# Shift adds of the routed tokens on GpSimd, and the router's softmax ahead of the expert loop

### What does this kernel compute?

```python
def _moe(h, m, P):
    B, T, D = h.shape
    xf = h.reshape(B * T, D)                      # (640, 1024)
    logits = jnp.einsum('nd,de->ne', xf, P['router'][m], preferred_element_type=jnp.float32)
    probs = jax.nn.softmax(logits, axis=-1)
    top_p, top_i = lax.top_k(probs, TOP_K)
    top_p = top_p / jnp.sum(top_p, axis=-1, keepdims=True)
    gates = jnp.sum(jax.nn.one_hot(top_i, N_EXPERTS, dtype=jnp.float32) * top_p[..., None], axis=1)
    y = jnp.zeros_like(xf)
    for e in range(N_EXPERTS):
        y = y + gates[:, e:e + 1].astype(xf.dtype) * _swiglu(
            xf, P['moe_w_gate'][m, e], P['moe_w_up'][m, e], P['moe_w_down'][m, e])
    return y.reshape(B, T, D)

# h = _rmsnorm(x, g) * (1 + scf) + sf : the shift sf is added to each token row
```

### What does the change do?

The five shift adds go from VectorE to GpSimd, where they all stand ahead of the scatters. The softmax with the weights of each token goes from behind the expert loop to the routing: the maximum and the subtraction stand ahead of the comparisons, the exponential of ScalarE behind its scaling of `htok`, and the rest behind the one-hot rows. One product of 320 columns with a repeated 64-column mask becomes five of 64 columns.

```diff
--- before.py
+++ after.py
@@ -738,6 +738,10 @@
 
             pool.wait_ge(late_rows_done, PAIRS_BEFORE[1] + len(ADA_PAIRS[1]))
             nc.gpsimd.tensor_copy(router32, router_w[:]).then_inc(router_ready, 1)
+            for t in range(TT):
+                pool.wait_ge(shift_row_ready, 2)
+                pool.wait_ge(htok_scaled, t + 1)
+                nc.gpsimd.tensor_tensor(htok[:, t, :], htok[:, t, :], shift_row[t // (TT - 1)], ALU.add).then_inc(htok_ready, 1)
             pool.wait_ge(rows_ready, 1)
             pool.wait_ge(zero_rows, 16 * 2 * XTILES)
             for t in range(TT):
@@ -1069,6 +1073,8 @@
                 act.wait_ge(main_done, MAIN[("htok", t)] + 1)
                 o = 1024 * (MAIN[("htok", t)] % 3)
                 nc.scalar.activation(htok[:, t, :], ps[:, o:o + 1024], ACT.Copy, scale=token_rstd[:, t:t + 1]).then_inc(htok_scaled, 1)
+            act.wait_ge(lmax_ready, 1)
+            nc.scalar.activation(rt[:, 0], rt[:, 0], ACT.Exp).then_inc(lexp_ready, 1)
 
 
             def tr_hi(dst, bank, n, kn):
@@ -1128,9 +1134,6 @@
                 expert_hi(s, False)
             expert_hi(SLOTS - 1, True)
 
-
-            act.wait_ge(lmax_ready, 1)
-            nc.scalar.activation(rt[:, 0], rt[:, 0], ACT.Exp).then_inc(lexp_ready, 1)
 
             def last_square(t):
                 act.wait_ge(x_upd, 32 + t + 1)
@@ -1578,23 +1581,19 @@
             def flat(a):
                 return a.rearrange("p t e o -> p t (e o)")
 
-            shift_rows = [shift_row[t // (TT - 1)] for t in range(TT)]
-
-            def add_shift(t):
-                dve.wait_ge(htok_scaled, t + 1)
-                dve.wait_ge(shift_row_ready, 2)
-                nc.vector.tensor_tensor(htok[:, t, :], htok[:, t, :], shift_rows[t], ALU.add).then_inc(htok_ready, 1)
-
+            link(nc.vector.reduce_max(rv[:, 0], lg[:], AXX))
+            link(nc.vector.tensor_tensor(rt[:, 0], lg[:], rv[:, 0].unsqueeze(2).to_broadcast([P, TT, NE]), ALU.subtract))
+            nc.vector.drain().then_inc(lmax_ready, 1)
             link(nc.vector.tensor_tensor(cmp_a[:], by_o, by_e, ALU.is_gt))
             link(nc.vector.tensor_tensor(cmp_b[:], by_o, by_e, ALU.is_equal))
-            link(nc.vector.tensor_tensor(flat(cmp_b[:]), flat(cmp_b[:]), small[:, 0:64].unsqueeze(1).to_broadcast([P, TT, NE * NE]), ALU.mult))
+            for t in range(TT):
+                link(nc.vector.tensor_tensor(cmp_b[:, t], cmp_b[:, t], tri8, ALU.mult))
             link(nc.vector.tensor_tensor(flat(cmp_a[:]), flat(cmp_a[:]), flat(cmp_b[:]), ALU.add))
             link(nc.vector.reduce_sum(rt[:, 1], cmp_a[:], AXX))
             nc.vector.tensor_scalar(rt[:, 4], rt[:, 1], 2.0, None, ALU.is_lt).then_inc(sel_ready, 1)
             link(nc.vector.tensor_scalar(rt[:, 2], rt[:, 1], 0.0, None, ALU.is_equal))
             link(nc.vector.tensor_scalar(rt[:, 3], rt[:, 1], 1.0, None, ALU.is_equal))
 
-            add_shift(0)
             dve.wait_ge(aux_done, AUX[("rank",)] + 1)
             link(nc.vector.tensor_copy(rt[:, 7].rearrange("p t e -> p (t e)"), AUXP[:, TT * NE:2 * TT * NE]))
             for t in range(1, TT):
@@ -1629,8 +1628,19 @@
                 link(nc.vector.tensor_scalar(onehot[:, t], iota, rv[:, 1, t:t + 1], None, ALU.is_equal))
                 nc.vector.scalar_tensor_tensor(onehot[:, t], iota, rv[:, 2, t:t + 1], onehot[:, t],
                                                ALU.is_equal, ALU.add).then_inc(onehot_ready, 1)
-                if t + 1 < TT:
-                    add_shift(t + 1)
+
+            dve.wait_ge(lexp_ready, 1)
+            link(nc.vector.reduce_sum(rv[:, 3], rt[:, 0], AXX))
+            link(nc.vector.reciprocal(rv[:, 4], rv[:, 3]))
+            link(nc.vector.tensor_tensor(rt[:, 0], rt[:, 0], rv[:, 4].unsqueeze(2).to_broadcast([P, TT, NE]), ALU.mult))
+            for c in range(2):
+                link(nc.vector.tensor_tensor(rt[:, 6], rt[:, 2 + c], rt[:, 0], ALU.mult))
+                link(nc.vector.reduce_sum(rv[:, 5 + c], rt[:, 6], AXX))
+            link(nc.vector.tensor_tensor(rv[:, 7], rv[:, 5], rv[:, 6], ALU.add))
+            link(nc.vector.reciprocal(rv[:, 8], rv[:, 7]))
+            for c in range(2):
+                link(nc.vector.tensor_tensor(rv[:, 9 + c], rv[:, 5 + c], rv[:, 8], ALU.mult))
+
 
             def piece_lo(s, n):
 
@@ -1702,20 +1712,6 @@
             expert_lo(SLOTS - 1, True)
 
 
-            link(nc.vector.reduce_max(rv[:, 0], lg[:], AXX))
-            link(nc.vector.tensor_tensor(rt[:, 0], lg[:], rv[:, 0].unsqueeze(2).to_broadcast([P, TT, NE]), ALU.subtract))
-            nc.vector.drain().then_inc(lmax_ready, 1)
-            dve.wait_ge(lexp_ready, 1)
-            link(nc.vector.reduce_sum(rv[:, 3], rt[:, 0], AXX))
-            link(nc.vector.reciprocal(rv[:, 4], rv[:, 3]))
-            link(nc.vector.tensor_tensor(rt[:, 0], rt[:, 0], rv[:, 4].unsqueeze(2).to_broadcast([P, TT, NE]), ALU.mult))
-            for c in range(2):
-                link(nc.vector.tensor_tensor(rt[:, 6], rt[:, 2 + c], rt[:, 0], ALU.mult))
-                link(nc.vector.reduce_sum(rv[:, 5 + c], rt[:, 6], AXX))
-            link(nc.vector.tensor_tensor(rv[:, 7], rv[:, 5], rv[:, 6], ALU.add))
-            link(nc.vector.reciprocal(rv[:, 8], rv[:, 7]))
-            for c in range(2):
-                link(nc.vector.tensor_tensor(rv[:, 9 + c], rv[:, 5 + c], rv[:, 8], ALU.mult))
             for t in range(TT):
                 for c in range(2):
                     ins = nc.vector.tensor_scalar(weigh_by[:, t, c, :], ident[:], rv[:, 9 + c, t:t + 1], None, ALU.mult)
```

### What did one profiled run look like?

How to read it: one execution, slowest core, us unless ns; L and a number is a source line. 1 busy time by engine, 2 the same in 40 slices (tenths; PEclk the granted TensorE clock), 3 DMA queues, 4 the chain that set the end, 5 groups by cost and what they waited for, 6 DMA issues and landing times. The chain is left out here.

```text
span 2229.4 us, 32251 instructions
## 1 busy us (share of the span) xinstructions
PE 2120.5 (95%) x12409; PEld 1842.2 (83%) x12409; DVE 1347.6 (60%) x1448; ACT 1143.2 (51%) x1419; POOL 118.1 (5%) x142
## 2 busy tenths in 40 slices
PE   5999999999999999899989998999999999999996
PEld 2898567999999999788856787888888888888885
DVE  4426543543423443532743356998988898998884
ACT  3315553322212222421655336788877788777763
POOL 0030100000000000013010011000000000000001
PEclk8999999999999999999999999999999999999998
DMA  9210045346423212312004519999999999999964
GB/s 290 94 57 31 1 151 170 95 142 212 152 71 95 71 54 76 114 39 80 8 0 153 170 36 396 386 386 388 387 386 386 386 386 388 386 387 386 386 247 142
DMA packets 281711, 455.41 MB, mean 204 GB/s; under 512 B 12368, under 2 KB 160720, under 8 KB 281616
## 3 DMA queue, kind: packets, MB, share of 16 engines
q1 hardware_dynamic: 267040, 419.74, 53.5%
q0 software_dynamic: 7920, 28.84, 3.3%
q10 hardware_dynamic: 6656, 5.47, 0.8%
HBM read 426.07 MB, written 27.95 MB: 204 GB/s over the span
## 5 line engine op out<-in xcount | busy, mean ns | idle before, releaser
L1640 DVE TENSOR_TENSOR w_lo<-mraw,w_hi 128x1792 fp32r<-128x1792 f32 (+2 forms) x306 | 642.9, 2111 | 93.4 <-ACT w_hi L1083 92.3
L1083 ACT ACTIVATE w_hi<-mraw 128x1792 fp32r<-128x1792 f32 (+2 forms) x306 | 541.8, 1775 | 181.9 <-PE ps L2271 155.8
L1194 DVE TENSOR_TENSOR sub_lo<-zone,sub_hi 128x1024 fp32r<-128x1024 f32 (+2 forms) x118 | 135.7, 1152 | 305.2 <-ACT sub_hi L794 305.2
L2269 PE MATMUL ps<-w_hi,xs_lo 128*128 128x448 f32 (+1 forms) x816 | 311.1, 381 | 8.4 <-DVE w_lo L1640 7.7
L2271 PE MATMUL ps<-w_hi,xs_hi 128*128 128x448 f32 (+1 forms) x816 | 305.8, 375 | 0.0
L2270 PE MATMUL ps<-w_lo,xs_hi 128*128 128x448 f32 (+1 forms) x816 | 305.5, 374 | 0.0
L794 ACT ACTIVATE sub_hi<-zone 128x1024 fp32r<-128x1024 f32 (+2 forms) x118 | 115.5, 980 | 185.6 <-PE ps L1897 98.8
L2269 PEld LDWEIGHTS ps<-w_hi,xs_lo 128*128 128x128 f32 x816 | 153.6, 188 | 34.8 <-DVE w_lo L1640 15.7
L2271 PEld LDWEIGHTS ps<-w_hi,xs_hi 128*128 128x128 f32 x816 | 153.6, 188 | 19.8
L2270 PEld LDWEIGHTS ps<-w_lo,xs_hi 128*128 128x128 f32 x816 | 153.8, 189 | 18.5
L1368 DVE TENSOR_REDUCE stat<-ps 128x2 f32<-128x1536 f32 (+3 forms) x80 | 92.4, 1157 | 114.1 <-PE ps L1981 97.5
(11 more groups left out here) (285 smaller groups left out, 3552.4 us busy)
## 6 DMA issues: line engine op xcount, KB each, us to landing
mraw<-in_moe_w_down SPq DMA_DIRECT2D x68, 1024.0 KB, 13.6
mraw<-in_moe_w_gate SPq DMA_DIRECT2D x68, 896.0 KB, 13.0
mraw<-in_moe_w_up SPq DMA_DIRECT2D x68, 896.0 KB, 13.3
zone<-in_w_ada SPq DMA_DIRECT2D x48, 1024.0 KB, 5.9
mraw<-in_moe_w_gate SPq DMA_DIRECT2D x34, 1024.0 KB, 14.1
mraw<-in_moe_w_up SPq DMA_DIRECT2D x34, 1024.0 KB, 14.2
mraw<-in_moe_w_down SPq DMA_DIRECT2D x34, 768.0 KB, 13.3
zone<-in_w_in SPq DMA_DIRECT2D x14, 1024.0 KB, 5.4
```

Source lines behind the costliest of these rows:

```text
L1083: nc.scalar.activation(w_hi[:, n % SPLITS, a], mraw[:, n % MRING, a], ACT.Copy).then_inc(w_hi_ready, 1)
L1194: nc.vector.tensor_tensor(sub_of(LO, q), raw_w, sub_of(HI, q).bitcast(f32), ALU.subtract).then_inc(t_split, 1)
L1640: nc.vector.tensor_tensor(w_lo[:, n % SPLITS, a], mraw[:, n % MRING, a], w_hi[:, n % SPLITS, a].bitcast(f32), ALU.subtract).then_inc(w_spl ...
L2269: nc.tensor.matmul(out, a_lo, b_hi, start=start, stop=False)
```

### How long did it take before?

| | us |
|---|---|
| median of three runs | 2228.88 |
| lowest and highest | 2226.77, 2231.03 |
| the profiled execution's own time | 2231.03 |
| its span | 2229.4 |
| busy TensorE (matmul) | 2120.5 (95%) |
| busy VectorE | 1347.6 (60%) |
| busy ScalarE | 1143.2 (51%) |
| busy GpSimd | 118.1 (5%) |

### Faster or slower?

Change in run time: +0.51%.

The changed kernel takes 2241.96 us in the median of six runs (2234.83 to 2242.85), the kernel before 2229.17 us beside it (2226.77 to 2231.39). The ratio is 1.0051 with a 95% interval of 1.0036 to 1.0065: it is slower by about 11 us, and by 8 us at the lower end of the interval. (The ratios here are those on record, which are not the quotients of the two medians.) The profiled execution took 2239.68 us, its span is 2238.1 us, 8.7 us more than before.

What follows compares the result with a forecast made beforehand. The prediction took full DMA engines to bound the expert loop, which ends when a fixed number of bytes has moved. Start of loads 0, hole 0.5 and tail 0 gave 2228.88 + 0.5 = 2229.4 us, range 2226.0 to 2234.5 us.

Steps and rivals of the forecast that it cites:

- the later start of the expert loads: VectorE's routing chain ahead of the expert loop: extra 1.35 us absorbed in idle time; term 0, perhaps 0.5 us.
- slowest case: Late scatters hold back the loads by 4.1 us, routing chain loses 1.3 us beside GpSimd's adds: 2234.3 us.
- the gain: Scatters on GpSimd no longer beside VectorE's adds, 0.95 instead of 1.47 us each, giving back about 2 us.
- What the extra VectorE work costs: Routing chain: about 0.6 us ahead of it plus 0.75 us for short products, 1.35 us absorbed in 1.68 us idle.
- That the loop ends when its bytes have been moved: Expert loop from 1334 us: DMA full (share 0.99, then 1.05), end set by a fixed number of bytes.
- The hole in the traffic: Before about 1360 us: first scatter 4 us later behind GpSimd's adds, queued loads cover; 0 to 2 us, taken as 0.5.
- the forecast 1334.6: End of GpSimd's five adds ahead of the scatters, about 12.9 us from 1321.7 us.
- The tail: Behind the loop: softmax of about 3 us leaves, but the combine's matmuls wait on gathered rows; term 0.

### Why was the prediction wrong?

The prediction was hardly any change, 2229.4 us in a range up to 2234.5; the kernel took 2241.96 us, 1.0051 times the time before (interval 1.0036 to 1.0065).

**The main cause.** GpSimd's five adds ran beside VectorE's routing chain and held it up. The time from the logits to the first expert load grew from 11.09 to 19.03 us, by 7.94 us, and the expert loop of 839 us behind it kept its length. With the adds back on VectorE and all else of the change kept, that time was 11.08 us and the kernel's ratio to before 1.0005 (0.9989 to 1.0021); with the adds on GpSimd as the only change it was 17.83 us and the ratio 1.0039 (1.0026 to 1.0052).

**The step that failed** is the term for the later start of the expert loads, which the prediction put at 0, "perhaps 0.5 us if GpSimd's adds slow VectorE", and at 1.3 us in its slowest case. It was 7.94 us. The adds were counted as work on an idle engine and a mild drag on VectorE; in fact each held one VectorE instruction until it was over. The sum of the traced pieces: four such waits of 2.04, 2.07, 1.50 and 1.84 us (each an instruction's duration less that of its undisturbed sister or predecessor), 7.45 us; a fifth wait of 2.03 us, of which 1.43 us came through, as the rest lay under TensorE's ranking products; plus 1.37 us for the maximum, the subtraction, the drain and the short products; less 2.31 us of slack used up (TensorE began the ranking products 2.46 us behind VectorE's comparison before, and 0.15 us behind it after): 7.94 us.

The contest of the two engines stood in the prediction's own numbers, in the other direction: it counted GpSimd's scatters at 1.47 us beside VectorE's shift adds and at 0.95 us alone, and took the gain from it. That VectorE would wait for GpSimd's adds was not worked out.

Which instructions wait is to be seen in the run with the adds held back behind the routing: beside the adds, a product of two operands in SBUF took 2.29 and 2.04 us for 40 columns, while a reduction of 40 columns took 0.20 us and a one-hot comparison of 128 columns with one operand in PSUM (`ps` in the rows, where the matmuls write) 0.35 us. The Trainium skill, SBUF — State Buffer, "Who interferes with whom", says that a VectorE instruction with two SBUF inputs contends with a GpSimd instruction that reads SBUF, and that `tensor_reduce` never contends on trn2; "Summary: rules for kernel authors" of the same page says that the second one to issue fully blocks until the first finishes. These rows agree. The first section names `tensor_scalar` too, where it runs in a two-port mode. The trace does not tell the mode, but in the changed kernel the comparisons of 40 columns, `tensor_scalar` in fp32 from SBUF to SBUF, took 1.68 and 2.21 us beside the adds instead of 0.18.

**The trace of the kernel before showed it.** In the first layer the rotary products of GpSimd met a split on VectorE; its timeline:

```profile
79.48 1.23 DVE L1194 TENSOR_TENSOR sub_lo<-zone,sub_hi 128x1024 fp32r<-128x1024 f32 x1 [11.72 <-ACT sub_hi L794]
80.09 0.77 POOL L725 COPY zone<-zone 96x128 f32<-96x128 f32 x1 [77.78 <-ACT zone L817]
80.92 1.27 POOL L726 TENSOR_TENSOR zone<-zone,cos_m 96x512 f32<-96x512 f32 x1
80.98 2.29 DVE L1194 TENSOR_TENSOR sub_lo<-zone,sub_hi 128x1024 fp32r<-128x1024 f32 x1 [0.27 <-ACT sub_hi L794]
```

The same split takes 1.23 us alone and 2.29 us where a GpSimd product of 1.27 us began just ahead of it; and GpSimd's copy of 96 x 128, 0.29 us later in the kernel, took 0.77 us where VectorE had begun first. The largest duration of a group beside its median (2.29 against 1.23 us) gives such a place away; the group's mean, 1.25 us, does not.

**What the extra VectorE work costs: right with the adds left on VectorE.** The prediction had about 1.35 us for the softmax's first steps and the five short products, absorbed in VectorE's idle time. They measured 1.37 us; with the adds on VectorE 0.33 us of idle time was left and the ratio was 1.0005. In the changed kernel the stalls had used the idle time up, TensorE waited 3.86 us for VectorE instead, and the extra work came through: the time from the logits to the first load was 19.03 us, against 17.83 us with the adds on GpSimd as the only change.

**That the loop ends when its bytes have been moved: not borne out, though what was drawn from it held.** That the loop passes a late start on is right: it took 839.11 us before and 838.86 us after, and with a delay of 8.34 us put into the routing chain of the kernel before it took 838.91 us, at a ratio of 1.0033 (1.0019 to 1.0047). But the DMA share of 1.05 does not make DMA its limit. These are waits of the kernel before from 1400 to 2150 us (us in total, times, longest), and a window behind them:

```profile
ACT w_hi L1083 <- PE ps L2271: 148.9, 200, 1.2
...
ACT w_hi L1083 <- DMA mraw<-in_moe_w_up: 2.3, 3, 0.8
ACT w_hi L1083 <- DMA mraw<-in_moe_w_gate: 1.0, 1, 1.0
ACT w_hi L1083 <- DMA mraw<-in_moe_w_down: 0.8, 1, 0.8
```

```profile
2150.00:2160.00 10.00, 10.00 (x48) 8.29 (x47) 8.51 (x7) 7.27 (x5) 0.00 (x0) 1.00 0.07 27
```

ScalarE, the first to read a landed piece, waited 148.9 us for TensorE to be done with a buffer of split weights and 4.1 us for pieces to land. From 2150 to 2160 us the DMA engines were at 0.07, nearly all loads done, while TensorE was busy all the time, and the loop's last result was copied at 2169.18 us. Only at the start does TensorE wait for the loads: from 1350 to 1360 us it was busy for 4.95 of 10 us. Behind that TensorE is the limit, and DMA, done less than 20 us earlier, is close to being one. Either begins with the first load, so a late first load moves the end by as much; in this the prediction was right by luck.

**The hole in the traffic, put at 0.5 us: right in size, but not for the reason given.** The adds ended at 1335.1 us, close to the forecast 1334.6, yet the scatters did not trail the loads, since both waited for the delayed routing: the first scatter came 0.52 us behind the first load, as before. The prediction's slowest case, in which late scatters hold back the loads, was not what happened here. It is real where it is provoked: with the adds held until the row numbers were written, the loads waited 8.4 us for the adds and 11.2 us for the scatters, the DMA share fell to 0.78, the loop grew to 845.46 us, and the ratio was 1.0032 (1.0017 to 1.0048).

**The tail, put at 0: right.** Without the softmax the combine weights are ready 3.18 us behind the start of the last copy instead of 6.40 (2178.03 to 2181.21 us, and 2169.18 to 2175.58 us), but the combine's matmuls start 12.60 us behind it, and 12.85 us before the change (at 2190.63 and 2182.03 us), on the gathered rows.

**What stays open.** The traced chain gives 7.9 us and the two profiled spans differ by 8.7 us, at the lower end of the measured 8 to 14.5 us (interval times 2229 us). The 8.7 us are the 7.94, less 0.40 us by which the loop and the tail were shorter, and 1.16 us by which the logits came later (1320.14 against 1318.98 us), with TensorE's granted clock at 0.61 on average from 1320 to 1326 us, so mostly at 1.2 and not at 2.4 GHz, against 0.79 before. TensorE was busy for all 6 us of that stretch, and for 5.62 us before. The run with the delay, which is the kernel before up to that point, shows 0.63, so this is not put down to the change. The 7.94 us are themselves the difference of one profiled execution of each kernel. Whether anything more than they are belongs to the change was not settled.

### What carries over to other kernels?

Moving work to an idle engine is not free where its instructions hold up those of a busy one, as GpSimd's adds of 2.4 us did with VectorE's products, sums and comparisons here. Before elementwise work goes to GpSimd, look at what VectorE does in the same microseconds, and if it is a chain of short instructions with two SBUF operands that others wait for, count what is left of a GpSimd instruction for each one that meets it (1.5 to 2.1 us here). Where a loop has no slack behind its first transfers, it matters when the first one starts and that the next ones are not held back: here 7.9 us ahead of the first load came out at the end, and so did 6.4 us of loads held back in the run with the late adds. A full DMA share does not yet make DMA the limit; look at what the engine that reads the loads waits for. Taking work off the end of a kernel gains nothing while another wait, here the gather, ends later.

### What did the runs show of the hardware?

The wait falls on whole instructions and not in proportion to the work: a sum of 8 columns, 0.17 us alone, took 2.02, 2.28 and 2.27 us beside three adds of 2.35 us that followed one another, in the kernel before with the adds alone moved to GpSimd. VectorE got through one of these sums for each add, while all five adds of that run kept to 2.35 to 2.68 us: here the engine with the long instructions hardly noticed the contest, and the chain of short ones paid for it.
